# Attention of a two-layer trunk: q and k of a head turned in one block, spread by SBUF transfers, two heads ahead

**Trace summary.** The page is one execution under the profiler, slowest core; times in us unless marked ns, Lnnn a source line. Parts: engine busy times, 40 slices in busy tenths (PEclk is TensorE's granted clock), DMA queues, the critical chain, the costliest instruction groups (busy, mean ns, idle before and its releaser), DMA issues. The chain is left out here.

```text
span 3063.2 us, 44236 instructions
## 1 busy us (share of the span) xinstructions
PE 2982.6 (97%) x14830; PEld 2497.6 (82%) x14830; DVE 2278.5 (74%) x3685; ACT 1441.4 (47%) x3127; POOL 1075.5 (35%) x773
## 2 busy tenths in 40 slices
PE   8999999999999999999999999999998999999999
PEld 6778887978878888888888888899887888888877
DVE  6699997889378888889843331899548888889862
ACT  4484436878243333344432211888534333334431
POOL 2105545566223333311122545677323333320020
PEclk9999999999999999999999999999999999999999
DMA  5323334222314573476211334333122465266511
GB/s 190 120 61 102 97 122 109 48 56 69 131 61 149 156 156 103 143 254 194 90 47 42 107 100 138 83 68 75 49 90 91 158 158 139 83 229 225 158 56 48
DMA packets 282455, 349.07 MB, mean 114 GB/s; under 512 B 88317, under 2 KB 181293, under 8 KB 282285
## 3 DMA queue, kind: packets, MB, share of 16 engines
q1 hardware_dynamic: 262188, 289.19, 30.2%
q0 software_dynamic: 20096, 57.68, 7.2%
HBM read 268.70 MB, written 112.20 MB: 124 GB/s over the span
## 5 line engine op out<-in xcount | busy, mean ns | idle before, releaser
L2208 DVE TENSOR_SCALAR_CACHE_REDUCE k_x<-k_x,l0in_cand,l0in_want 128x384 bf16<-128x384 f32 (+1 forms) x186 | 175.0, 1003 | 1.2 <-DVE l0in_before L2203 0.2
L2671 POOL DMA_DIRECT2D acts<-k_x x88 | 49.7, 565 | 303.5 <-DVE k_x L2806 303.5
L78 PE MATMUL l1in_acc<-k_w_lo,k_hi 128*128 128x512 f32 x384 | 150.9, 393 | 2.4 <-PEq L99 2.4
L79 PE MATMUL l1in_acc<-k_w_hi,k_lo 128*128 128x512 f32 x384 | 150.1, 391 | 0.0
L80 PE MATMUL l1in_acc<-k_w_hi,k_hi 128*128 128x512 f32 x384 | 150.0, 391 | 0.0
L2574 ACT ACTIVATE k_x<-k_x 128x512 f32<-128x512 f32 x88 | 55.6, 632 | 183.8 <-DVE k_x L2792 183.8
L739 DVE TENSOR_TENSOR l1in_sq<-l1in_out 128x512 f32<-128x512 f32 x32 | 38.5, 1202 | 107.9 <-ACT l1in_out L676 107.9
L1669 DVE TENSOR_TENSOR l1dil_pt_lo<-l1dil_ring,l1dil_pt_hi 128x512 fp32r<-128x512 f32 x192 | 101.9, 553 | 4.7 <-ACT l1dil_pt_hi L1605 2.3
L1685 DVE CUSTOM_DVE_ANT_0 l1dil_s<-l1dil_s,l1mix_sliding 128x128 f32<-128x128 f32 (+7 forms) x128 | 97.3, 761 | 8.4 <-PE l1dil_s L1769 5.5
L1605 ACT ACTIVATE l1dil_pt_hi<-l1dil_ring 128x512 fp32r<-128x512 f32 x192 | 92.5, 492 | 22.7 <-PE l1dil_ring L1752 21.4
L2748 DVE TENSOR_TENSOR l0ff_w_lo<-l0ff_raw_g,l0ff_w_hi 128x512 fp32r<-128x512 f32 x63 | 75.7, 1202 | 33.2 <-ACT l0ff_w_hi L2545 33.2
(11 more groups left out here) (749 smaller groups left out, 10976.3 us busy)
## 6 DMA issues: line engine op xcount, KB each, us to landing
l_right_sums<-in_w_down POOLq DMA_DIRECT2D x24, 1408.0 KB, 10.2
acts<-k_x POOLq DMA_DIRECT2D x88, 256.0 KB, 2.3
k_raw<-in_w_in_odd SPq DMA_DIRECT2D x24, 512.0 KB, 4.0
l0ff_raw_g<-in_w_gate SPq DMA_DIRECT2D x11, 1024.0 KB, 5.5
l0ff_raw_u<-in_w_up SPq DMA_DIRECT2D x11, 1024.0 KB, 7.3
l0ff_a<-acts SPq DMA_DIRECT2D x44, 256.0 KB, 5.6
l0ff_d_one<-in_w_down SPq DMA_DIRECT2D x44, 256.0 KB, 3.4
l1ff_raw_g<-in_w_gate SPq DMA_DIRECT2D x11, 1024.0 KB, 5.4
```

The costliest lines, as they stand in the source:

```text
L78: pe.matmul(out, a_hi, b_lo, start=start, stop=False)
L79: pe.matmul(out, a_lo, b_hi, start=False, stop=False)
L2208: tick(dve.tensor_scalar(hits[:, cols], score[:, cols], cand[:, i:i + 1].bitcast(F32), want[:, i:i + 1], ALU.is_ge, ALU.add, accum_out=exc ...
```

**Old kernel.**

| | before |
|---|---|
| median of three runs | 3063.64 us (3063.26 to 3064.3) |
| span of the profiled execution | 3063.2 us |
| busy: TensorE, VectorE | 2982.6 us (97%), 2278.5 us (74%) |
| busy: ScalarE, GpSimd | 1441.4 us (47%), 1075.5 us (35%) |
| first to last turned block of `l0foxa`, start | 480.0 to 632.2 us |
| first to last turned block of `l1dil`, start | 1917.2 to 2186.6 us |
| granted clock of TensorE, 1950 to 2160 us | 1.00 of full speed |

**Task.**

```python
SEQ, HEAD_DIM, D_MODEL, DEPTH = 1024, 64, 1024, 2

def rmsnorm(x, g):
    xf = x.astype(jnp.float32)
    y = xf * lax.rsqrt(jnp.mean(xf * xf, axis=-1, keepdims=True) + EPS)
    return (y * g.astype(jnp.float32)).astype(x.dtype)

def rope(x, pos):
    ...
    return jnp.concatenate([x1 * cos - x2 * sin, x2 * cos + x1 * sin], axis=-1).astype(x.dtype)

def even_mixer(h, w_in, b_f, qn_a, kn_a, qn_b, kn_b, w_out):
    ...
    qa = rmsnorm(heads(qa, N_HEADS_A), qn_a)
    ka = rmsnorm(heads(ka, N_HEADS_A), kn_a)
    log_f = jax.nn.log_sigmoid(fa.astype(jnp.float32) + b_f.astype(jnp.float32))
    out_a = fox_attention(qa, ka, heads(va, N_HEADS_A), log_f)
    qb = rope(rmsnorm(heads(qb, N_HEADS_B), qn_b), pos)
    kb = rope(rmsnorm(heads(kb, N_HEADS_B), kn_b), pos)
    ...
    out_b = dsa_attention(qb, kb, heads(vb, N_HEADS_B), qi, ki, wi, topk)
    ...

def odd_mixer(h, w_in, qn_c, kn_c, w_out):
    ...
    q = rope(rmsnorm(q.reshape(B, S, N_HEADS_C, HEAD_DIM), qn_c), pos)
    k = rope(rmsnorm(k.reshape(B, S, N_HEADS_C, HEAD_DIM), kn_c), pos)
    return dilated_attention(q, k, v).reshape(B, S, -1) @ w_out
```

**Modification.** The stage buffer of a head holds q and k side by side (64 columns each), so one turned block has q on partitions 0 to 63 and k on 64 to 127; an item `t` replaces an item `q` and an item `k`. ScalarE rounds the block into `kh`, VectorE writes its rest into `kl`. SyncE then starts two SBUF transfers that carry the q rows to `q2` (rounded part to partitions 0 to 63, rest to 64 to 127), waits for them, and starts two that copy the k rows of `kh` and `kl` over the q rows. The turn runs two heads ahead, so the loads of q and k run four heads ahead and GpSimd prepares two heads before the stage. The first head of a stage is turned as before, from a buffer `opening`; the second is turned before the loop. Items, banks and what hangs on them are listed anew; the decay column is turned two heads ahead too.

```diff
 ROPE_ORDER = Order(
     rows=((0, 2, 1, 3), (4, 6, 5, 7)),
     items=[
-        ("q", 0), ("k", 0), ("p", 0, 0), ("p", 0, 1), ("p", 0, 2), ("k", 1), ("f", 1), ("p", 0, 3), ("q", 1), ("p", 1, 0), ("p", 1, 1),
+        ("p", 0, 0), ("p", 0, 1), ("p", 0, 2), ("t", 0), ("f", 1), ("p", 0, 3), ("t", 1), ("p", 1, 0), ("p", 1, 1),
         ("p", 1, 2), ("p", 1, 3), ("f", 0), ("p", 1, 4), ("p", 1, 5), ("p", 1, 6), ("p", 1, 7)],
+    banks=(0, 1, 2, 0, 1, 2, 0, 2, 1, 2, 0, 1, 2, 0, 1, 2),
...
-        self.stage = [place("stage0", [2, NT, 2, HD], STRIP_AT), place("stage1", [2, NT, 2, HD], STRIP_AT + 32 * KB)]
+        self.stage = [place("stage0", [NT, 2, HD], STRIP_AT), place("stage1", [NT, 2, HD], STRIP_AT + 32 * KB)]
+        self.opening = place("opening", [2, NT, 2, HD], STRIP_AT)
...
+    def gained(self, pool, stage, step):
+
+        for i in range(2):
+            pool.tensor_tensor(stage[:, :, i, :], self.xn[:, i, :, :],
+                               self.gains[:, i:i + 1, :].to_broadcast([P, NT, HD]), ALU.mult).then_inc(step, 1)
...
+        else:
+            pool.tensor_tensor(stage[:, :, :, :].rearrange("p t i d -> p i t d"), self.ra[:, :, :, :], self.rb[:, :, :, :],
+                               ALU.add).then_inc(step, 1)
...
+            def spread(h, b, turned_at):
+
+                sp.wait_ge(drained, turned_at)
+                for part, rows in ((kh, slice(0, HD)), (kl, slice(HD, P))):
+                    sp.dma_start(q2[rows, b, :].bitcast(F32), part[0:HD, b, :].bitcast(F32)).then_inc(q_moved[b], 16)
+                sp.wait_ge(q_moved[b], doubled(h, b))
+                for part in (kh, kl):
+                    sp.dma_start(part[0:HD, b, :].bitcast(F32), part[HD:P, b, :].bitcast(F32)).then_inc(k_doubled[b], 16)
+
+            def body(h, b, more):
+                if not isinstance(h, int) or h:
+                    sp.wait_ge(pv_done, h * 12)
+                    load_v(h + 1, 1 - b)
+                if more:
+                    sp.wait_ge(raw_free, h + 3)
+                    load(h + 4, b)
+                spread(h + 2, b, nth_drained(h, ("t", 1)))
...
-                dst = {"q": q2, "k": kh}[kind] if kind != "c" else crow
+                dst = {"q": q2, "k": kh, "t": kh}[kind] if kind != "c" else crow
...
+                            if item == ("t", 0):
+                                act.wait_ge(s_done, row_tile(h, 1, 3) + 1)
+                            round_turn(item, b, BANKS[n])
...
+                    elif kind == "t":
+                        src = staged[:, t, :, :].rearrange("p i d -> p (i d)")
...
-                            if i == 0 and (ahead or not first):
-                                pe.wait_ge(drained, (h + ahead - 1) * M + (M0 + TURNED_BEFORE[g] + 1))
+                            if ahead and (g, i) == (0, 0):
+                                pe.wait_ge(k_doubled[1 - b], doubled(h + 1, 1 - b))
...
-            for n, item in enumerate(FIRST):
-                if n >= 3 and FIRST[n - 3][0] == "c":
+            for n, (item, h) in enumerate(FIRST):
+                if n >= 3 and FIRST[n - 3][0][0] == "c":
                     pe.wait_ge(rounded, n - 2)
                 elif n >= 3:
-                    pe.wait_ge(drained, sum(it[0] != "c" for it in FIRST[:n - 2]))
-                turn(item, 0, n % 3)
-            pe.wait_ge(drained, M0)
-            pe.wait_ge(rounded, N0)
+                    pe.wait_ge(drained, sum(it[0] != "c" for it, _ in FIRST[:n - 2]))
+                turn(item, h, n % 3, second=h == 1)
+            pe.wait_ge(drained, 4)
```

More of the change, by code:

```diff
@@ L723, in _ @@
                 pool.wait_ge(n_step, 8)
-                next_head.rotate(pool, next_head.stage[0], n_step, 8)
+                next_head.rotate(pool, next_head.opening, n_step, 8)
                 pool.wait_ge(n_step, 12)
@@ L1273, in _ @@
                     p_turn(j)
-Order = namedtuple("Order", "rows items logits maxima exps values copies")
+Order = namedtuple("Order", "rows items banks logits maxima exps values copies")
 FOX_ORDER = Order(
@@ L1332, in __init__ @@
         if second_at is not None:
-            self.second_stage = place("second_stage", [2, NT, 2, HD], second_at)
-            self.second_raw = place("second_raw", [2, NT, HD], second_at + 8 * KB)
+            self.second_stage = place("second_stage", [NT, 2, HD], second_at[0])
+            self.second_raw = place("second_raw", [2, NT, HD], second_at[1])
         self.xn = place("xn", [2, NT, HD], STRIP_AT + (12 if self.fox else 20) * KB)
@@ L1367, in scaled_ahead, with gained_twice, column @@
                                self.rstd[:, :, grp + b:grp + b + 1].to_broadcast([P, NT, HD]), ALU.mult).then_inc(step, 1)
[L1369 to L1375, removed]
+    def gained_twice(self, pool, step):
+        for i in range(2):
+            pool.tensor_tensor(self.opening[:, i, :, :, :], self.xn[:, i, :, :].unsqueeze(2).to_broadcast([P, NT, 2, HD]),
+                               self.gains[:, i:i + 1, :].unsqueeze(1).to_broadcast([P, NT, 2, HD]), ALU.mult).then_inc(step, 1)
+    def gained(self, pool, stage, step):
+        for i in range(2):
+            pool.tensor_tensor(stage[:, :, i, :], self.xn[:, i, :, :],
+                               self.gains[:, i:i + 1, :].to_broadcast([P, NT, HD]), ALU.mult).then_inc(step, 1)
+    def column(self, pool, b, h, step):
+        pool.tensor_copy(self.col[:, b, :], self.decay[:, :, bass.ds(h, 1)].rearrange("p t o -> p (t o)")).then_inc(step, 1)
     def tables_ahead(self, pool, tab_in, step):
@@ L1393, in rotate, with attention_stage @@
         pool.wait_ge(step, n + 3)
[L1394 to L1399, removed]
+        if stage is self.opening:
+            twice = lambda x: flat(x).unsqueeze(2).to_broadcast([P, 2 * NT, 2, HD])
+            pool.tensor_tensor(stage[:, :, :, :, :].rearrange("p i t c d -> p (i t) c d"), twice(self.ra), twice(self.rb),
+                               ALU.add).then_inc(step, 1)
+        else:
+            pool.tensor_tensor(stage[:, :, :, :].rearrange("p t i d -> p i t d"), self.ra[:, :, :, :], self.rb[:, :, :, :],
+                               ALU.add).then_inc(step, 1)
+def attention_stage(nc, name, head, vsplit, v_at, nh, masks, merged, m_at, ident, fold, causal, mask_load=None,
                     v_written=None, next_head=None, next_out=None):
@@ L1403, in attention_stage @@
     q_grp, k_grp = head.groups
-    raw, xn, stage, gains = head.raw, head.xn, head.stage, head.gains
+    raw, xn, stage = head.raw, head.xn, head.stage
     order = FOX_ORDER if FOX else ROPE_ORDER
-    ROWS, ITEMS = order.rows, order.items
+    ROWS, ITEMS, BANKS = order.rows, order.items, order.banks
     KEYS = (4, 8)
     AT = [{t: sum(s + 1 for s in rows[:i]) * P for i, t in enumerate(rows)} for rows in ROWS]
-    FIRST = [it for it in ITEMS if it[0] in "qkc"]
+    TURNS = [it for it in ITEMS if it[0] in "tc"]
+    FIRST = [("q", 0), ("k", 0), ("q", 1), ("k", 1)] + [it for it in TURNS if it[0] == "c"]
+    FIRST = [(it, 0) for it in FIRST] + [(it, 1) for it in TURNS]
     ROUNDED = [it for it in ITEMS if it[0] != "f"]
     DRAINED = [it for it in ITEMS if it[0] != "c"]
-    N, N0, R, M, M0 = len(ITEMS), len(FIRST), len(ROUNDED), len(DRAINED), 4
-    LAST_IN_BANK = [max(n for n in range(N) if n % 3 == b) for b in range(3)]
-    TURNED_BEFORE = [max(DRAINED.index((c, half)) for c in "qk" for half in range(g + 1)) for g in range(2)]
+    N, N0, R, M, M0 = len(ITEMS), len(FIRST), len(ROUNDED), len(DRAINED), 6
+    LAST_TURN = ITEMS.index(TURNS[-1])
+    PREVIOUS = [max((m - N * (m >= n) for m in range(N) if m != n and BANKS[m] == BANKS[n])) for n in range(N)]
     EXPS_BEFORE = ((-1, -1, 0, 0), (2, 4, 5, 6))
@@ L1442, in attention_stage @@
         raw_in = [st.sem(f"raw_in{b}") for b in range(2)]
+        q_moved = [st.sem(f"q_moved{b}") for b in range(2)]
+        k_doubled = [st.sem(f"k_doubled{b}") for b in range(2)]
         turned, rounded, drained = (st.sem(n) for n in ("turned", "rounded", "drained"))
@@ L1446, in attention_stage, with present @@
         block = st.block()
-        LOOP = nh // 2 - 1
+        LOOP = nh // 2 - 2
         def heads(engine, body):
-            body(0, 0, True, False)
+            body(0, 0, True, True, False)
             with engine.Fori(0, LOOP) as j:
[L1453 to L1459, removed]
+                body(2 * j + 1, 1, False, True, False)
+                body(2 * j + 2, 0, False, True, False)
+            body(nh - 3, 1, False, True, False)
+            body(nh - 2, 0, False, False, False)
+            body(nh - 1, 1, False, False, True)
+        def present(item, look):
+            return look or item[0] not in "tc"
         def key_tile(h, g, k):
@@ L1483, in nth_drained, with doubled @@
             return h * M + (M0 + DRAINED.index(item) + 1)
+        def doubled(h, b):
+            return h * 16 + 16 * b
         @block.sync
@@ L1502, in _ @@
                 load_v(b, b)
+            spread(1, 1, M0)
```

(134 more changed lines are left out.)

38 lines of the change are left out of this document (18 added, 20 removed), and 4 rows, old and new, of the table values.

**After the run.** Run time went up by 1.6%.

The changed kernel takes 3112.42 us (median; 3109.57 to 3115.58), the kernel before 3063.45 us beside it: a ratio of 1.016, 95% interval 1.0146 to 1.0175. It is 49 us slower.

A forecast was written before the change was run, and what follows sets the result against it. TensorE was taken to bound the attention stages; of at most 63 us saved there, 32 us (rotary) and about 14 us (forgetting) make 46 us, less 2 us for longer openings: 3019 us, range 3002 to 3044.

The forecast's parts named there:

- Less 2 us for longer openings: Start of the attention stages: longer openings were to take 2 us off the 46 us gain.
- 8 transposes at 272 ns: TensorE, each further head: 8 fewer transposes were to drop 2.18 us, at most 63 us over 29 heads.
- 46 us were to reach the end: Attention stages together: 32 us from 22 rotary heads plus about 14 us from 7 forgetting heads.
- the 210 us of 210: Steady stretch of layer 1's 16 heads: TensorE busy throughout, about 13 heads, 16.15 us a head, so taken as the bound.
- 14.7 us in the rotary stages: Two rotary stages: time a head after the change, a gain of about 1.45 us for 22 heads.
- the danger: Rotary stages: engines nearly level at 13.97, 13.90 and 13.10 us a head, with less filler while TensorE awaits a drained bank.
- the 32 us of the forecast: Two rotary stages: total gain from about 1.45 us a head over 22 heads.
- most of 2.18 us a head, about 14 us: Forgetting stage: 8 further turns a head on TensorE alone let 7 heads keep most of the gain.
- The way named to the other side: Queued transfers take 17 us, first logits await doubled k, heads exceed 18 us, ending near 3110 us; slower by over 0.2%: 0.11.
- the 2.3 to 5.6 us of the estimate: Added SBUF transfers: landing times of other 256 KB transfers, from which two phases were estimated at 8 to 11 us.

**Why the prediction was wrong.**

The forecast was 3019 us, 44 us faster; the kernel took 3112.42 us against 3063.45 us, 49 us slower. In what follows the opening of a stage runs from its first turn to the first long turn of the exponentials (in the second half of head 0), and its steady part from there to its last long turn.

**Main cause: the opening of each stage.** "Less 2 us for longer openings" was the largest single miss: the three openings grew by 40.3 us. Turning two heads ahead needs head 2 within head 0, while the loads of heads 2 and 3 were placed in SyncE's program behind the transfers of head 1, which wait for that head's turn and then for each other. In the dilated stage these loads were issued at 1959.4 us, TensorE came to the turn of head 2 at 1961.6 us and stood still until 1974.9 us, when GpSimd had scaled and rotated the data. The waits were 7.1, 13.3 and 13.2 us. With only these loads moved to the start of the stage, the kernel took 3084.9 us instead of 3112.4 us, and the waits fell to 4.6 us in all: 27.5 of the 49 us lost. The openings were then still 12.6 us longer than before, and the cause of that stays open; the turn of the second head now lies in them, and single waits of 1.7 and 2.9 us for GpSimd and of 1.0 to 1.8 us for the doubled k are seen.

**The price of a transpose was taken from its duration.** 8 transposes at 272 ns gave 2.18 us a head and 63 us in all, of which 46 us were to reach the end. In the timeline before, four transposes delay the next matmul by 0.36 us, so eight are worth 0.72 us and 232 at most 21 us. With the old order kept and 8 transposes a head left out, the kernel took 3050.9 instead of 3062.2 us: 11.3 us is what their removal brings where nothing else changes. Part of the rest became a wait: in the dilated stage the weight load ahead of a turn then waited 0.32 us a head for VectorE to drain the bank. The Trainium skill (Perfetto Trace Analysis, Identifying the Most-Contended Engine) says that matmul busy time is no good measure of distance to the roofline, since matmuls are pipelined. By that rule the 210 us of 210 for which TensorE was busy proved less than the forecast read from it, and the trace agrees: the spans overlap, 272 ns against 0.09 us.

**A head was to take 14.7 us in the rotary stages, and took about 16.4 us, where it had taken 16.2 us.** The forecast named the danger (less filler while TensorE waits for a drained bank) but priced it at 0.7 us a head. Sixteen items do not divide by three banks, and the new list takes bank 2 again after two items, at the first and third long turn, where VectorE's subtraction is longest; a wait of 0.56 us stands before the third in every head. With that step moved to the narrow turns at the end of the list, and the loads first as above, the two rotary stages lost 15.3 us of steady time and the whole kernel 17.0 us (3084.9 to 3068.0 us), so the bank order is shown as the second cause. Their steady time was then 9.6 us below that of the kernel before, about what leaving out the transposes alone brings there (9.0 us), and not the 32 us of the forecast. The Trainium skill (Perfetto Trace Analysis, Optimization Strategy) says that a gap that keeps repeating can mean too little SBUF or PSUM for the next tile; the trace agrees in that the wait was for a bank to be drained, but here the number of banks was the same and their order made the gap.

**The forgetting stage was to keep most of 2.18 us a head, about 14 us, and kept nothing:** 129.4 us before, 130.0 us after. Leaving out the transposes alone brought 1.6 us there (127.8 us), so most of the 14 us were never to be had. In the changed kernel TensorE also has new waits, for the exponentials (0.34 us) and for a drained turn (0.38 us) in a head. Which change of its list makes them stays open.

**The way named to the other side, transfers that come too late, was not it,** though its time, 3110 us, lies near the measured one; that closeness is luck. Each transfer of 256 KB landed in 2.9 to 3.6 us (medians of the dilated stage), within the 2.3 to 5.6 us of the estimate, and with those of all heads from the fourth of each stage on left out the time stayed at 3084.4 against 3084.9 us.

The misses, measured by these runs: 38.3 us in the openings (2 forecast, 40.3 measured), 34.7 us in the price of the transposes (46 against 11.3) and 17.0 us in the bank order, 90 of the 93 us between forecast and time.

The loss, from the runs: 49.0 us, of which 27.5 go with the place of the loads and 17.0 with the bank order; the kernel with both mended still stands 5.8 us above the one before (the kernel before took 3063.5 us beside the changed one and 3062.2 us beside the others, hence the 1.3 us too much), with a steady part 9.0 us shorter and openings 13.8 us longer.

**What to carry to other kernels.**

Work that is turned a step earlier needs its loads a step earlier as well, so follow the first pass through a loop on every queue: a wait in a queue's program holds all loads written behind it. Price an instruction on a pipelined engine by the delay of the next start, not by its duration, and compare the start of one iteration with the start of the next. When items leave a list that shares a ring of banks, look at how many items later each bank is taken again, and put an unavoidable early reuse where the drain is shortest.

**What the hardware showed that was not expected.**

- Four transposes of 128x128 in a row move the next matmul by 0.36 us at a granted clock of 1.00, though each lasts 272 ns from start to end: 0.09 us each.
- Right after TensorE's 13.2 us of standing still the granted clock was 0.50, its level of 1.2 GHz: there four transposes took 1.09 instead of 0.60 us and moved the next matmul by 0.74 us. The average of that opening was 0.66, against 0.81 in the shorter opening before and 1.00 in the steady stretch of both.
- Copies of 256 KB between partitions of SBUF landed in 2.9 to 3.6 us (medians). The share of the DMA engines rose from 0.29 to 0.59 in the steady stretch, and no cost of it was seen: without the copies the long turns of the dilated stage took 251.3 us from first to last, with them 251.7 us.
